# The first block of a projection in eight banks, with its value tiles in another order

## The chip, the cores and the metric

The kernel runs on the 8 cores of one Trainium2 chip, one program on all of them. Each core has TensorE (PE, matmuls into PSUM), VectorE (DVE), ScalarE (ACT), GpSimd (POOL) and SyncE (SP, which issues most of the transfers). The metric is the device time of the slowest core in microseconds. The cores do not talk to one another.

## The reference

One layer of an encoder over 2048 positions of width 1024, in float32: a norm, one projection into q, k, v and three convolution parts, attention with four heads and a relative bias, a short convolution, the output projection, and a gated feed-forward part. What matters here is the beginning:

```
u  = rms_norm(x, norm_mix_g)          # x: (2048, 1024)
q, k, v, b, c, h = split(u @ w_in)
attn = diff_attention(q, k, v, lam, rel_bias)
...
x = x + concat(attn, conv) @ w_out
x = x + SwiGLU(rms_norm(x))           # then a last rms_norm
```

## The kernel before

Each core holds 256 queries of its own, and makes the keys and values of all 2048 positions by itself. Every float32 operand is split into a high and a low part (`x_hi`, `x_lo` and so on), and every product is three matmuls: high by high, high by low, low by high (`PASSES`). High parts are made on ScalarE, low parts on VectorE (or, in places, GpSimd).

The positions come in 4 blocks of 512 (`BLOCKS`), the width of 1024 in 8 slices of 128 (`KT`). In a block, the keys of the four heads take 4 PSUM banks (`k_bank`) and 12 matmuls a slice; a value tile of 128 positions takes one bank and 3 matmuls a slice, and there are four tiles (0 to 3). Only two banks (`v_bank`) are for values. In the first block, nothing is in the chip yet: SP loads slice after slice of x, w_k and w_v, 256 KB each, and for each slice ScalarE makes `x_hi`, `wk_hi`, squares, `wv_hi`, VectorE `x_lo`, `wk_lo`, `wv_lo`, and GpSimd adds the squares up. TensorE takes a slice for the keys and for value tiles 0 and 1 as it comes; tiles 2 and 3 follow, each over all 8 slices (`values_of`). The norm is applied afterwards: the sums of squares become means on TensorE (`stats_of`), `rstd_col` on GpSimd, and a row spread over the partitions by TensorE (`spread_of`), by which VectorE scales the keys (`split_k`) and ScalarE and VectorE the values (`v_hi`, `v_lo`). The norm's weight `gain` is applied to x when it is split.

Between these, TensorE makes the relative bias in 5 chunks (`bias_chunk`) in banks 6 and 7 in turn, and ScalarE copies each out (`keep_bias`). Banks 6 and 7 also hold the means and the spread row.

Every engine runs its own list of instructions in the order in which the code stands, and waits on semaphores; nothing is reordered by a scheduler. So the order of ScalarE's list (`split_x`, `keep_row`, `v_hi`, `split_k`, `keep_bias`) decides what a wait of TensorE for one of them drags along.

Attention goes in 8 units (`UNITS`: four heads, two tiles of 128 queries): TensorE makes scores, VectorE adds the bias (`add_bias`), ScalarE takes exponentials, GpSimd mixes two of them (`mix`: a scale at L503 and a sum at L506 for each half, with `recip` from VectorE), TensorE turns the result in groups of 4 (`turn_group`), ScalarE and VectorE split it (`split_group`), and TensorE multiplies by the values. In the last two units VectorE has no bias to add any more, and makes the low parts of w_out there (`split_w_out`), which the output projection needs (`project_both`).

In the trace, L1237 is a matmul of the keys, L1245 of the values, L1260 a bias chunk, L1270 the means, L1279 the spread row; L863, L877 and L882 are `x_lo`, `wk_lo` and `wv_lo` of the first block.

Of the kernel before, what the change touches and what calls it, by code (L numbers as in the profile page):

```python
# [39 lines left out]
OWN_LOADS = 8  # L40
OWN_AHEAD = 6
V_FIRST = KEY_TILES // 2
W_OUT_SPLITS = {2: (0,), 3: (1,), 4: (2,), 5: (3,)}
CONV_GROUPS = 4
REL = SEQ + OWN
# [36 lines left out]
def build(nc, x_blocks, x_own_t, x_own, norm_mix_g, w_k, w_v, w_own, lambda_q1, lambda_k1, lambda_q2, lambda_k2, subln_g,  # L82
# [5 lines left out]
    with ExitStack() as kept:  # L88
# [41 lines left out]
        def at(offset, name, shape, dt=FP32):  # L130
            return nc.alloc_sbuf_tensor_at(name, shape, dt, offset=base + offset)
# [11 lines left out]
                  for i, X in enumerate((X0, X1))]  # L143
        k_scaled = at(STAGE, "k_scaled", [P, 2, BANK])
        k_part = [at(STAGE + 4 * K + 8 * K * n, f"k_{'hi' if n == 0 else 'lo'}", [P, HEADS, BANK], F32R) for n in range(2)]
        v_part = [at(STAGE + 20 * K + 8 * K * n, f"v_{'hi' if n == 0 else 'lo'}", [P, BLOCKS, ATT], F32R) for n in range(2)]
        sq = at(STATS, "sq", [P, 2, 2, BANK])
        acc = at(STATS + 8 * K, "acc", [P, BANK])
# [71 lines left out]
        z_bank = [banks[:, 4 + i].rearrange("p (k q) -> p k q", q=P) for i in range(Z_BANKS)]  # L220
        y_banks = (6, 7, 2, 3)

        def tile_bank(n):
            return banks[:, TILE_BANKS[n] if n < len(TILE_BANKS) else 4 + n % 4]

# [6 lines left out]
        first_loaded = sems("first_x_wk_and_k_heads_loaded_and_v_stored", KT)  # L232

        w_rows_loaded = sems("w_v_w_out_and_w_down_loaded", DOWN_SLOTS)
        first_squared, first_added = sem("first_squared"), sem("first_added")
        x_hi_ready, x_lo_ready, wk_hi_ready, wk_lo_ready, wv_hi_ready, wv_lo_ready = map(
            sem, ("x_hi_ready", "x_lo_ready", "wk_hi_ready", "wk_lo_ready", "wv_hi_ready", "wv_lo_ready"))
# [2 lines left out]
        k_done, k_scaled_ready, k_hi_ready, k_lo_ready, k_stored = map(  # L240
            sem, ("k_done", "k_scaled_ready", "k_hi_ready", "k_lo_ready", "k_stored"))
        v_done, v_hi_ready, v_lo_ready = map(sem, ("v_done", "v_hi_ready", "v_lo_ready"))
        v_pair_stored, V_BEFORE = first_loaded[4:6], 32
        xo_loaded, wo_loaded = sem("xo_loaded"), sems("wo_loaded", OWN_LOADS)
        xo_hi_ready, xo_lo_ready, wo_hi_ready, wo_lo_ready = map(sem, ("xo_hi_ready", "xo_lo_ready", "wo_hi_ready", "wo_lo_ready"))
# [39 lines left out]
        def _(sp):  # L285
# [7 lines left out]

            for kt in range(KT):
                sp.dma_start(x_raw[0][:, kt], x_blocks[0, :, kt]).then_inc(first_loaded[kt], 16)
                sp.dma_start(wk_raw[:, kt], w_k[:, kt]).then_inc(first_loaded[kt], 16)
                if kt == 0:
                    sp.dma_start(gain[:, :], norm_mix_g).then_inc(gain_loaded, 16)
                sp.dma_start(wv_raw[:, kt], w_v[:, kt]).then_inc(w_rows_loaded[kt], 16)
            for up in (0, N_BUCKETS):  # L300
                sp.dma_start(rel_wide[up:up + N_BUCKETS, 0:HEADS], rel_bias).then_inc(rel_loaded, 16)
# [238 lines left out]
        def _(act):  # L540
# [29 lines left out]
                nc.scalar.activation(wo[own_slot(n)][0][:, :, :], wo_raw[own_slot(n)][:, :, :], ACT.Copy).then_inc(wo_hi_ready, 1)  # L570


            act.wait_ge(consts_set, 1)
            nc.scalar.activation(lam_exp[:, 0:1], mean_col[:, :], ACT.Copy).then_inc(lam_exped, 1)
            act.wait_ge(gain_loaded, 16)
            for kt in range(KT):
                act.wait_ge(first_loaded[kt], 32)
                nc.scalar.activation(x_part[0][0][:, kt], x_raw[0][:, kt], ACT.Copy, scale=gain[:, kt:kt + 1]).then_inc(x_hi_ready, 1)
                nc.scalar.activation(wk[0][:, kt], wk_raw[:, kt], ACT.Copy).then_inc(wk_hi_ready, 1)
# [29 lines left out]
            def v_hi(b, tt):  # L609
                n = 4 * b + tt  # L610
                if tt == 0:
                    act.wait_ge(rstd_ready, b + 1)
                if b and tt % 2 == 0:
                    act.wait_ge(v_pair_stored[tt // 2], V_BEFORE + 32 * b)
                act.wait_ge(v_done, n + 1)
                nc.scalar.activation(v_part[0][:, tt], v_bank[n % 2], ACT.Copy, scale=rstd_col[:, n:n + 1]).then_inc(v_hi_ready, 1)


            split_x(1, 0)
            keep_row(0)  # L620
            v_hi(0, 0)
            v_hi(0, 1)
            split_k(0)
            keep_bias(0)
            keep_bias(1)
            split_x(1, 1)
            v_hi(0, 2)
            keep_bias(2)
            split_x(1, 2)
            v_hi(0, 3)  # L630
            keep_bias(3)
            keep_bias(4)
            split_x(1, 3)
            act.wait_ge(lam_summed, 2)
# [220 lines left out]
        def _(dve):  # L855
# [86 lines left out]
            def v_lo(b, tt):  # L942
                n = 4 * b + tt
                dve.wait_ge(v_hi_ready, n + 1)
                nc.vector.scalar_tensor_tensor(v_part[1][:, tt], v_bank[n % 2], rstd_col[:, n:n + 1],
                                               v_part[0][:, tt].bitcast(FP32), ALU.mult, ALU.subtract).then_inc(v_lo_ready, 1)

            mean_of(0)
# [153 lines left out]
            for u in range(UNITS):  # L1102
                h, t = divmod(u, TILES)
                if t == 0 and h >= 2:
                    att_of(h - 2)
                for g in range(GROUPS):
                    if u == 0 and g == 0:
                        recip(1)
                    split_group(u, g)
                    if g == 1 and 0 < u < UNITS - 1:  # L1110
                        recip(u + 1)
                    if u == 0 and g == 0:
                        conv_tile(OWN_TILES - 1)
                    if u + 2 < UNITS:
                        add_bias(u + 2, g)
                    elif u + 2 == UNITS and g < GROUPS - 1:
                        split_w_out(g + 1)
                    if u + 3 == UNITS and g == GROUPS - 1:
                        split_w_out(0)
                    if g == 0 and t == 1 and h:  # L1120
                        head_mean_of(h - 1)
                    if u == 0 and g == 3:
                        conv_lo(CONV_GROUPS - 1)
                    if g == 1 and t == 0 and h >= 2:
                        att_lo(h - 2)
# [98 lines left out]

        @block.tensor
        def _(pe):
            def keys_kt(b, kt):
# [3 lines left out]
                for h in range(HEADS):  # L1231
                    if kt == 0 and b:
                        pe.wait_ge(k_scaled_ready, HEADS * (b - 1) + h + 1)
                    for n, (w, x) in enumerate(PASSES):
                        if b == 0 and kt == 0 and n == 0:
                            continue
                        last = nc.tensor.matmul(k_bank[h], wk[w][:, kt, h * P:(h + 1) * P], x_part[b % 2][x][:, kt],  # L1237
                                                start=(kt == 0 and n == 0), stop=(kt == KT - 1 and n == 2))
                    if kt == KT - 1:
                        last.then_inc(k_done, 1)  # L1240

            def values_kt(b, tt, kt):
                n = 4 * b + tt
                for i, (x, w) in enumerate(PASSES):
                    last = nc.tensor.matmul(v_bank[n % 2], x_part[b % 2][x][:, kt, tt * P:(tt + 1) * P], wv[w][:, kt],  # L1245
                                            start=(kt == 0 and i == 0), stop=(kt == KT - 1 and i == 2))
                if kt == KT - 1:
                    last.then_inc(v_done, 1)
# [32 lines left out]

            def values_of(b, tt):
                n = 4 * b + tt
                if n >= 2:
                    pe.wait_ge(v_lo_ready, n - 1)
# [31 lines left out]
            pe.wait_ge(wk_hi_ready, 1)  # L1317
            for h in range(HEADS):
                nc.tensor.matmul(k_bank[h], wk[0][:, 0, h * P:(h + 1) * P], x_part[0][0][:, 0], start=True, stop=False)
            for kt in range(KT):  # L1320
                if kt < KT - 1:
                    keys_kt(0, kt)
                if kt == KT - 2:
                    stats_of(0)
                if kt == KT - 1:
                    spread_of(0)
                    pe.wait_ge(x_lo_ready, KT)
                pe.wait_ge(wv_lo_ready, kt + 1)
# [46 lines left out]
            def score_piece(u, piece):  # L1375
# [2 lines left out]
                if 4 * u + piece >= 2:  # L1378
                    pe.wait_ge(bias_added, 4 * u + piece - 1)
                if t == 0 and half == 0:  # L1380
                    pe.wait_ge(k_loaded[h % 2][c], K_BEFORE + 16 * (h // 2 + 1))
# [294 lines left out]
```

## Time and profile before

| | |
|---|---|
| median of 3 runs | 544.42 us (542.9 to 544.61) |
| the profiled execution | 542.5 us, its span 540.7 us on the slowest core |
| spans of the 8 cores | 536.1 to 540.7 us |
| PE busy | 525.5 us (97% of the span) |
| DVE, ACT, POOL busy | 300.8, 256.7, 147.5 us |
| chain that ended last | PE 85%, DVE 4%, ACT 2%, DMA 2%, POOL 2% |

The rows come from one execution under the profiler; its own time, 542.5 us, lies a little under the median. A row of the timeline has the start and the duration in microseconds, the engine and the line, the operation with what it writes and reads, and in brackets the idle time of the engine just before it and what ended that. TensorE is busy nearly all of the time, so the places to look at are the few where it waits.

### The profile page before, as it was taken

To read this page: it belongs to the slowest core of one execution; us is meant where nothing else is said; L and a number is where in the kernel's file an instruction comes from. 1 tells how busy PE (TensorE), PEld (TensorE's weight loads), DVE (VectorE), ACT (ScalarE), POOL (GpSimd) and SP (SyncE) were. 2 spreads that over 40 slices of the span, in tenths; PEclk is the share of its full clock that TensorE was granted. 3 is DMA by queue.
4 is the path that set the end of the run, shared out by engine and by line. 5 is a ranking of instruction groups with operands and counts; after the bars stand their busy time and mean duration, and the time that the engine had idled before them with its cause. 6 is when DMAs were issued, how large, how long until landed. Compare 5 with 4: busy or idle time off the path is not lost.

```text
span 540.7 us, 6830 instructions; the slowest of 8 cores (536.1 to 540.7 us)
## 1 busy us (share of the span) xinstructions
PE 525.5 (97%) x2677; PEld 440.8 (82%) x2677; DVE 300.8 (56%) x403; ACT 256.7 (47%) x374; POOL 147.5 (27%) x112
## 2 busy tenths in 40 slices
PE   8799999999999999999999989999999999999995
PEld 7687788888888889999788878788888888888883
DVE  1966805754315354468979956726645545378231
ACT  4765504453113455555687828446344354276121
POOL 0521600527100221558789881220000000000000
PEclk9899999999999999999999999999999999999998
DMA  7990851380619859897978498149445554386111
GB/s 166 251 254 19 235 222 37 118 309 3 156 27 284 318 161 328 237 292 239 316 239 233 122 280 299 76 165 319 176 162 196 221 199 156 155 300 180 65 39 39
DMA packets 42391, 102.67 MB, mean 190 GB/s; under 512 B 4020, under 2 KB 20404, under 8 KB 37684
## 3 DMA queue, kind: packets, MB, share of 16 engines
q1 hardware_dynamic: 42072, 101.72, 58.7%
q10 hardware_dynamic: 288, 0.52, 0.3%
q8 instruction: 21, 0.34, 0.2%
q14 instruction: 10, 0.08, 0.1%
HBM read 84.37 MB, written 17.86 MB: 189 GB/s over the span
## 4 chain that ended last, share of the span: by engine, by line
PE 85%; DVE 4%; issue 4%; ACT 2%; DMA 2%; POOL 2%; SPq 0%; POOLq 0%; DVEq 0%
PE banks L1556 22%; PE banks L1245 16%; PE banks L1237 16%; PE banks L1581 8%; PE banks L1358 8%; PE banks L1384 4%; PE banks L1409 3%; PE banks L1434 2%; DMA wk_raw<-in_w_k 2%; PE banks L1395 2%; DVE exp L1021 1%; PE banks L1565 1%; DVE a_t_lo L1034 1%; ACT exp L680 1%; DVE w_out_lo L1083 1%
## 5 line engine op out<-in xcount | busy, mean ns | idle before, releaser
L1556 PE MATMUL banks<-gate_up_hi,z_t_hi 128*128 128x512 f32 x176 | 70.6, 401 | 0.0
L1556 PE MATMUL banks<-gate_up_hi,z_t_lo 128*128 128x512 f32 x176 | 69.0, 392 | 0.0
L1556 PE MATMUL banks<-gate_up_lo,z_t_hi 128*128 128x512 f32 x176 | 68.8, 391 | 0.0
L1134 DVE TENSOR_TENSOR gate_up_lo<-gate_up_raw,gate_up_hi 128x2048 fp32r<-128x2048 f32 x21 | 48.1, 2291 | 31.1 <-ACT gate_up_hi L781 31.1
L863 DVE SCALAR_TENSOR_TENSOR x_lo<-x_raw,gain,x_hi 128x512 fp32r<-128x512 f32 x32 | 41.7, 1333 | 21.2 <-ACT sq L551 16.0
L1237 PE MATMUL banks<-x_hi,wk_hi 128*128 128x512 f32 x124 | 49.6, 400 | 3.0 <-DVE wk_lo L877 3.0
L534 POOL TENSOR_TENSOR row_rstd<-row_mean,neg_half 128x1 f32<-128x1 f32 x4 | 2.2, 549 | 180.3 <-DVE row_mean L1218 178.1
L1245 PE MATMUL banks<-wv_hi,x_hi 128*128 128x512 f32 x128 | 51.2, 400 | 0.0
L1237 PE MATMUL banks<-x_lo,wk_hi 128*128 128x512 f32 x128 | 50.8, 397 | 0.2 <-DVE x_lo L863 0.2
L1237 PE MATMUL banks<-x_hi,wk_lo 128*128 128x512 f32 x128 | 50.9, 398 | 0.0
L1245 PE MATMUL banks<-wv_lo,x_hi 128*128 128x512 f32 x128 | 50.2, 392 | 0.0
L1245 PE MATMUL banks<-wv_hi,x_lo 128*128 128x512 f32 x128 | 50.2, 392 | 0.0
L781 ACT ACTIVATE gate_up_hi<-gate_up_raw 128x2048 fp32r<-128x2048 f32 x22 | 42.0, 1914 | 9.3 <-DMA gate_up_raw<-in_w_gate_up 9.3
L506 POOL TENSOR_TENSOR exp<-exp,exp 128x1024 f32<-128x1024 f32 x16 | 40.2, 2510 | 1.3
L1556 PEld LDWEIGHTS banks<-gate_up_hi,z_t_lo 128*128 128x128 f32 x176 | 33.0, 188 | 7.3
L1556 PEld LDWEIGHTS banks<-gate_up_lo,z_t_hi 128*128 128x128 f32 x176 | 33.1, 188 | 6.5
L1556 PEld LDWEIGHTS banks<-gate_up_hi,z_t_hi 128*128 128x128 f32 x176 | 33.1, 188 | 6.4
L823 ACT ACTIVATE hid_t_hi<-banks 128x256 fp32r<-128x256 f32 x22 | 8.5, 385 | 61.1 <-PE banks L1565 61.1
L1358 PE MATMUL banks<-xo_hi,w_own_hi 128*128 128x258 f32 x128 | 36.2, 283 | 0.0
L1358 PE MATMUL banks<-xo_lo,w_own_hi 128*128 128x258 f32 x128 | 36.1, 282 | 0.0
L1358 PE MATMUL banks<-xo_hi,w_own_lo 128*128 128x258 f32 x128 | 36.1, 282 | 0.0
L1581 PE MATMUL banks<-w_down_hi,hid_t_hi 128*128 128x512 f32 x88 | 34.7, 395 | 0.0
(166 smaller groups left out, 1210.8 us busy)
## 6 DMA issues: line engine op xcount, KB each, us to landing
gate_up_raw<-in_w_gate_up SPq DMA_DIRECT2D x22, 1024.0 KB, 7.6
w_down_raw<-in_w_down SPq DMA_DIRECT2D x22, 512.0 KB, 5.4
w_own_raw<-in_w_own SPq DMA_DIRECT2D x16, 512.0 KB, 6.8
k_stacked<-k_stacked SPq DMA_DIRECT2D x8, 1024.0 KB, 11.9
x_raw<-in_x_blocks SPq DMA_DIRECT2D x12, 512.0 KB, 7.9
window<-bias_vectors SPq DMA_DIRECT2D x4, 1088.0 KB, 9.6
k_stacked<-k_hi SPq DMA_DIRECT2D x8, 512.0 KB, 5.3
k_stacked<-k_lo SPq DMA_DIRECT2D x8, 512.0 KB, 7.0
```

Source lines behind the costliest of these rows:

```text
L506: nc.gpsimd.tensor_tensor(exp_0[u % 3][:, keys], exp_0[u % 3][:, keys], exp_1[u % 2][:, keys], ALU.add).then_inc(mixed_ready, 1)
L781: nc.scalar.activation(gu[c % 3][0][:, four], gu_raw[c % 3][:, four], ACT.Copy).then_inc(gu_hi_ready, 1)
L863: nc.vector.scalar_tensor_tensor(x_part[b % 2][1][:, kt], x_raw[b % 2][:, kt], gain[:, kt:kt + 1], x_part[b % 2][0][:, kt].bitcast(FP32), ...
L1134: nc.vector.tensor_tensor(gu[c % 3][1][:, four], gu_raw[c % 3][:, four], gu[c % 3][0][:, four].bitcast(FP32), ALU.subtract).then_inc(gu_lo ...
L1237: last = nc.tensor.matmul(k_bank[h], wk[w][:, kt, h * P:(h + 1) * P], x_part[b % 2][x][:, kt], start=(kt == 0 and n == 0), stop=(kt == KT ...
L1245: last = nc.tensor.matmul(v_bank[n % 2], x_part[b % 2][x][:, kt, tt * P:(tt + 1) * P], wv[w][:, kt], start=(kt == 0 and i == 0), stop=(kt ...
L1358: last = nc.tensor.matmul(bank[:, 0:HALO], wo[own_slot(n)][w][:, kt], xo[x][:, kt], start=(kt == 0 and i == 0), stop=(kt == KT - 1 and i = ...
L1384: last = nc.tensor.matmul(scores[piece % 2][:, b * BANK:(b + 1) * BANK], q_st[n][:, c, h, t * P:(t + 1) * P], k_st[h % 2][:, c, half * HAL ...
L1395: last = nc.tensor.transpose(turned[g % 2][:, i], exp_0[u % 3][:, kt * P:(kt + 1) * P], identity[:, :])
L1409: last = nc.tensor.matmul(o_bank[:, 0:OWN], v_head[v][:, kt], a_t[a][:, kt], start=(kt == 0 and n == 0), stop=(kt == KEY_TILES - 1 and n = ...
L1556: last = nc.tensor.matmul(banks[:, idx % 4], z_t[z][:, kt, t * P:(t + 1) * P], gu[c % 3][w][:, kt], start=(kt == 0 and i == 0), stop=(kt = ...
L1581: last = nc.tensor.matmul(banks[:, y_banks[2 * t + half]], hid_t[h][:, f, t * P:(t + 1) * P], wd[slot][w][:, half * BANK:(half + 1) * BANK ...
```

## The change

The norm's weight is no longer loaded by SP behind the first slice of w_k, but by ScalarE, as its first instruction. The first slice of w_k has a semaphore of its own, so ScalarE can split x before w_k is there.

In the first block all four value tiles get banks: tiles 0 and 1 take banks 6 and 7, tiles 2 and 3 the two banks `v_bank`. TensorE takes slices 0 to 3 (`SLICED`) for the keys and all four tiles; then tile 0 over slices 4 to 7, tile 1 likewise, the means, the keys head by head over slices 4 to 7, with the spread row and bias chunks between them, and tiles 2 and 3 over slices 4 to 7. Since banks 6 and 7 are wanted for the means and the spread row, ScalarE first copies tiles 0 and 1 out (`move_v` into `v_unscaled`). ScalarE's list for the first block changes its order a little.

At the end of attention, VectorE's `recip` of the last unit and the low parts of w_out change places with the splits of the turned groups. A count that TensorE waits for before the scores of a head follows from the new semaphore.

```diff
+SLICED = 4
...
+        def value_bank(n):
+            return banks[:, 6 + n] if n < 2 else v_bank[n % 2]
...
-                sp.dma_start(wk_raw[:, kt], w_k[:, kt]).then_inc(first_loaded[kt], 16)
-                if kt == 0:
-                    sp.dma_start(gain[:, :], norm_mix_g).then_inc(gain_loaded, 16)
+                sp.dma_start(wk_raw[:, kt], w_k[:, kt]).then_inc(first_loaded[kt] if kt else first_wk_loaded, 16)
...
+            nc.scalar.dma_start(gain[:, :], norm_mix_g).then_inc(gain_loaded, 16)
...
+            def move_v(n):
+                act.wait_ge(v_done, n + 1)
+                nc.scalar.activation(v_unscaled[:, n], value_bank(n), ACT.Copy).then_inc(v_moved, 1)
+
+            move_v(0)
+            move_v(1)
             split_x(1, 0)
-            keep_row(0)
             v_hi(0, 0)
             v_hi(0, 1)
+            keep_row(0)
             split_k(0)
             keep_bias(0)
+            split_x(1, 1)
             keep_bias(1)
-            split_x(1, 1)
             v_hi(0, 2)
             keep_bias(2)
             split_x(1, 2)
+            keep_bias(3)
             v_hi(0, 3)
-            keep_bias(3)
             keep_bias(4)
...
-                    if g == 1 and 0 < u < UNITS - 1:
+                    if g == 1 and 0 < u < UNITS - 2:
                         recip(u + 1)
...
-                    elif u + 2 == UNITS and g < GROUPS - 1:
-                        split_w_out(g + 1)
+                    elif u + 2 == UNITS and g == 0:
+                        split_w_out(1)
+                        recip(UNITS - 1)
+                    elif u + 2 == UNITS and g == GROUPS - 1:
+                        split_w_out(2)
+                    elif u + 1 == UNITS and g == 0:
+                        split_w_out(3)
...
-            for kt in range(KT):
-                if kt < KT - 1:
-                    keys_kt(0, kt)
-                if kt == KT - 2:
-                    stats_of(0)
-                if kt == KT - 1:
-                    spread_of(0)
-                    pe.wait_ge(x_lo_ready, KT)
+            for kt in range(SLICED):
+                keys_kt(0, kt)
                 pe.wait_ge(wv_lo_ready, kt + 1)
-                for tt in range(2):
+                for tt in range(4):
                     values_kt(0, tt, kt)
-            keys_kt(0, KT - 1)
+
+            def rest_of_values(tt):
+                for kt in range(SLICED, KT):
+                    pe.wait_ge(x_lo_ready, kt + 1)
+                    pe.wait_ge(wv_lo_ready, kt + 1)
+                    values_kt(0, tt, kt)
+
+            def rest_of_keys(h):
+                for kt in range(SLICED, KT):
+                    keys_kt(0, kt, (h,))
+
+            rest_of_values(0)
+            rest_of_values(1)
+            pe.wait_ge(v_moved, 1)
+            stats_of(0)
+            rest_of_keys(0)
+            pe.wait_ge(v_moved, 2)
+            spread_of(0)
+            rest_of_keys(1)
             bias_chunk(0)
+            rest_of_keys(2)
             bias_chunk(1)
-            values_of(0, 2)
+            rest_of_keys(3)
             bias_chunk(2)
-            values_of(0, 3)
+            rest_of_values(2)
             bias_chunk(3)
+            rest_of_values(3)
             bias_chunk(4)
```

TensorE's list where the last keys of the first block end, before (`onehot` and `rel_stacked` are the operands of a bias chunk, `x_hi_57` the high part of the block's x):

```order
L1237 MATMUL banks<-x_hi_57,wk_hi 128x512
L1237 MATMUL banks<-x_lo_58,wk_hi 128x512
L1237 MATMUL banks<-x_hi_57,wk_lo 128x512
L1260 MATMUL banks<-onehot,rel_stacked 128x512 [waits mean_ready,rel_lo_ready,rel_hi_ready]
L1260 MATMUL banks<-onehot,rel_stacked 128x512 [waits row_ready]
L1245 MATMUL banks<-wv_hi,x_hi_57 128x512 [waits v_lo_ready]
```

and the same place now, the last three matmuls of head 3 and what follows them:

```order
L1260 MATMUL banks<-x_hi_57,wk_hi 128x512 [waits wk_lo_ready,x_lo_ready]
L1260 MATMUL banks<-x_lo_58,wk_hi 128x512
L1260 MATMUL banks<-x_hi_57,wk_lo 128x512
L1283 MATMUL banks<-onehot,rel_stacked 128x512 [waits bias_kept]
L1268 MATMUL banks<-wv_hi,x_hi_57 128x512 [waits wv_lo_ready,x_lo_ready]
L1268 MATMUL banks<-wv_lo,x_hi_57 128x512
```

The first two bias chunks have moved up between the heads, and the third, which waits for a copy of ScalarE, now stands directly behind the last keys and ahead of value tile 2.

VectorE's list in units 6 and 7 of attention, before (`a_t_lo` is the low part of a turned group, `recip` that of the last unit, `w_out_lo` a low part of w_out):

```order
L1034 TENSOR_TENSOR a_t_lo<-banks,a_t_hi 128x4x128 [waits group_hi]
L1083 TENSOR_TENSOR w_out_lo_148<-w_out_raw_138,w_out_hi_147 128x1024 [waits wp_hi_ready]
L1034 TENSOR_TENSOR a_t_lo<-banks,a_t_hi 128x4x128 [waits group_hi]
L1028 RECIPROCAL recip<-exp_sum 128x1 [waits exp_ready]
L1083 TENSOR_TENSOR w_out_lo_150<-w_out_raw_139,w_out_hi_149 128x1024 [waits wp_hi_ready]
L1078 TENSOR_TENSOR mixed_lo<-att_m,mixed_hi 128x256 [waits att_hi_ready]
L1034 TENSOR_TENSOR a_t_lo<-banks,a_t_hi 128x4x128 [waits group_hi]
L1083 TENSOR_TENSOR w_out_lo_152<-w_out_raw_140,w_out_hi_151 128x1024 [waits wp_hi_ready]
```

and now:

```order
L1052 TENSOR_TENSOR a_t_lo<-banks,a_t_hi 128x4x128 [waits group_hi]
L1101 TENSOR_TENSOR w_out_lo_149<-w_out_raw_139,w_out_hi_148 128x1024 [waits wp_hi_ready]
L1046 RECIPROCAL recip<-exp_sum 128x1 [waits exp_ready]
L1052 TENSOR_TENSOR a_t_lo<-banks,a_t_hi 128x4x128 [waits group_hi]
L1096 TENSOR_TENSOR mixed_lo<-att_m,mixed_hi 128x256 [waits att_hi_ready]
L1052 TENSOR_TENSOR a_t_lo<-banks,a_t_hi 128x4x128 [waits group_hi] x2
L1101 TENSOR_TENSOR w_out_lo_151<-w_out_raw_140,w_out_hi_150 128x1024 [waits wp_hi_ready]
L1052 TENSOR_TENSOR a_t_lo<-banks,a_t_hi 128x4x128 [waits group_hi]
L1101 TENSOR_TENSOR w_out_lo_153<-w_out_raw_141,w_out_hi_152 128x1024 [waits wp_hi_ready]
```

The reciprocal stands one group earlier, and two of the four low parts of w_out stand two groups later.

## Rows read from the trace of the kernel before

**Rows 1.** The cores: span and mean granted TensorE clock.

```profile
core 3: 539.8 us, clock 0.997
core 4: 540.7 us, clock 0.993
```

**Rows 2.** Chain of waits, core 4, first block: start us, us, engine, line.

```profile
16.30 4.41 PE banks L1237 x12
...
41.33 0.79 PE banks L1270 x8
...
43.60 0.54 PE banks L1279 x4
...
45.53 2.72 PE banks L1237 x12
48.26 0.66 PE banks L1260 x2
48.92 5.68 PE banks L1245 x24
54.59 0.42 PE banks L1260
...
60.72 0.54 PE banks L1260 x2
```

**Rows 3.** Timeline and table, core 4; table ends in clock, DMA share, GB/s.

```profile
16.30 0.47 PE L1237 MATMUL banks<-x_hi,wk_hi 128*128 128x512 f32 x1 [2.96 <-DVE wk_lo L877]
...
18.00:20.00 2.00, 2.00 (x6) 1.62 (x5) 2.00 (x2) 2.00 (x5) 1.11 (x2) 0.50 0.99 283
```

**Rows 4.** Timeline, core 4, VectorE: the low part of slice 7 of w_v.

```profile
36.88 0.68 DVE L882 TENSOR_TENSOR wv_lo<-wv_raw,wv_hi 128x512 fp32r<-128x512 f32 x1
```

**Rows 5.** Timeline, core 3: slice 1, slice 7, block 1's first matmul.

```profile
13.85 1.75 DVE L877 TENSOR_TENSOR wk_lo<-wk_raw,wk_hi 128x512 fp32r<-128x512 f32 x1
...
37.43 0.68 DVE L882 TENSOR_TENSOR wv_lo<-wv_raw,wv_hi 128x512 fp32r<-128x512 f32 x1
...
59.01 0.50 PE L1237 MATMUL banks<-x_hi,wk_hi 128*128 128x512 f32 x1
```

**Rows 6.** Timeline, core 4: last head's keys scaled and split, two bias copies.

```profile
50.55 0.69 DVE L893 TENSOR_TENSOR k_scaled<-banks,rstd_row 128x512 f32<-128x512 f32 x1
...
51.28 0.63 ACT L607 ACTIVATE k_hi<-k_scaled 128x512 fp32r<-128x512 f32 x1 [0.76 <-DVE k_scaled L893]
51.82 1.05 ACT L594 ACTIVATE bias_sb<-banks 4x512 f32<-4x512 f32 x2
```

**Rows 7.** Timeline, core 4, end of attention: GpSimd, VectorE, TensorE's wait.

```profile
303.17 1.20 POOL L503 TENSOR_SCALAR exp<-exp,recip,ratio 128x1024 f32<-128x1024 f32 x1
304.45 2.42 POOL L506 TENSOR_TENSOR exp<-exp,exp 128x1024 f32<-128x1024 f32 x1
...
313.33 2.27 POOL L503 TENSOR_SCALAR exp<-exp,recip,ratio 128x1024 f32<-128x1024 f32 x1 [0.66 <-DVE recip L1028]
...
315.35 1.32 DVE L1083 TENSOR_TENSOR w_out_lo<-w_out_raw,w_out_hi 128x1024 fp32r<-128x1024 f32 x1
...
315.69 3.20 POOL L506 TENSOR_TENSOR exp<-exp,exp 128x1024 f32<-128x1024 f32 x1
...
318.94 1.09 PE L1395 MATMUL banks<-identity,exp 128*128 128x128 f32 x8 [1.63 <-POOL exp L506]
```

**Rows 8.** Timeline, core 4: SP's issue of the norm vector, ScalarE's wait.

```profile
1.64 0.42 SPq L298 DMA_DIRECT2D gain<-in_norm_mix_g  x1
...
7.06 0.72 ACT L578 ACTIVATE x_hi<-x_raw,gain 128x512 fp32r<-128x512 f32 x1 [4.83 <-DMA gain<-in_norm_mix_g]
```

**Rows 9.** Table, cores 4 and 1, and core 1's slice 7 in the timeline.

```profile
4.00:8.00 4.00, 4.00 (x23) 3.95 (x22) 0.00 (x0) 0.94 (x2) 0.00 (x0) 1.00 0.96 130
...
4.00:8.00 4.00, 4.00 (x24) 4.00 (x24) 0.59 (x1) 1.94 (x4) 0.00 (x0) 1.00 0.96 270
...
31.13 0.68 DVE L882 TENSOR_TENSOR wv_lo<-wv_raw,wv_hi 128x512 fp32r<-128x512 f32 x1
```

More of the change, by code:

```diff
@@ L145, in build @@
         k_part = [at(STAGE + 4 * K + 8 * K * n, f"k_{'hi' if n == 0 else 'lo'}", [P, HEADS, BANK], F32R) for n in range(2)]
+        v_unscaled = at(STAGE + 28 * K, "v_unscaled", [P, 2, ATT])
         v_part = [at(STAGE + 20 * K + 8 * K * n, f"v_{'hi' if n == 0 else 'lo'}", [P, BLOCKS, ATT], F32R) for n in range(2)]
@@ L234, in build @@
         w_rows_loaded = sems("w_v_w_out_and_w_down_loaded", DOWN_SLOTS)
+        first_wk_loaded = sem("first_wk_loaded")
         first_squared, first_added = sem("first_squared"), sem("first_added")
@@ L242, in build @@
         v_done, v_hi_ready, v_lo_ready = map(sem, ("v_done", "v_hi_ready", "v_lo_ready"))
+        v_moved = sem("first_values_moved_out_of_their_bank")
         v_pair_stored, V_BEFORE = first_loaded[4:6], 32
@@ L576, in _ @@
             for kt in range(KT):
-                act.wait_ge(first_loaded[kt], 32)
+                act.wait_ge(first_loaded[kt], 32 if kt else 16)
                 nc.scalar.activation(x_part[0][0][:, kt], x_raw[0][:, kt], ACT.Copy, scale=gain[:, kt:kt + 1]).then_inc(x_hi_ready, 1)
+                if kt == 0:
+                    act.wait_ge(first_wk_loaded, 16)
                 nc.scalar.activation(wk[0][:, kt], wk_raw[:, kt], ACT.Copy).then_inc(wk_hi_ready, 1)
@@ L615, in v_hi @@
                 act.wait_ge(v_done, n + 1)
-                nc.scalar.activation(v_part[0][:, tt], v_bank[n % 2], ACT.Copy, scale=rstd_col[:, n:n + 1]).then_inc(v_hi_ready, 1)
+                source = v_bank[n % 2]
+                if n < 2:
+                    act.wait_ge(v_moved, n + 1)
+                    source = v_unscaled[:, n]
+                nc.scalar.activation(v_part[0][:, tt], source, ACT.Copy, scale=rstd_col[:, n:n + 1]).then_inc(v_hi_ready, 1)
+            def move_v(n):
[3 more added lines that the diff above has]
+            move_v(1)
             split_x(1, 0)
-            keep_row(0)
             v_hi(0, 0)
             v_hi(0, 1)
+            keep_row(0)
             split_k(0)
             keep_bias(0)
+            split_x(1, 1)
             keep_bias(1)
-            split_x(1, 1)
             v_hi(0, 2)
@@ L944, in v_lo @@
                 dve.wait_ge(v_hi_ready, n + 1)
-                nc.vector.scalar_tensor_tensor(v_part[1][:, tt], v_bank[n % 2], rstd_col[:, n:n + 1],
+                source = v_unscaled[:, n] if n < 2 else v_bank[n % 2]
+                nc.vector.scalar_tensor_tensor(v_part[1][:, tt], source, rstd_col[:, n:n + 1],
                                                v_part[0][:, tt].bitcast(FP32), ALU.mult, ALU.subtract).then_inc(v_lo_ready, 1)
@@ L1226, in _, with keys_kt @@
         def _(pe):
-            def keys_kt(b, kt):
+            def keys_kt(b, kt, heads=range(HEADS)):
                 pe.wait_ge(x_lo_ready, KT * b + kt + 1)
@@ L1230, in keys_kt @@
                     pe.wait_ge(wk_lo_ready, kt + 1)
-                for h in range(HEADS):
+                for h in heads:
                     if kt == 0 and b:
@@ L1244, in values_kt @@
                 for i, (x, w) in enumerate(PASSES):
-                    last = nc.tensor.matmul(v_bank[n % 2], x_part[b % 2][x][:, kt, tt * P:(tt + 1) * P], wv[w][:, kt],
+                    last = nc.tensor.matmul(value_bank(n), x_part[b % 2][x][:, kt, tt * P:(tt + 1) * P], wv[w][:, kt],
                                             start=(kt == 0 and i == 0), stop=(kt == KT - 1 and i == 2))
@@ L1283, in values_of @@
                 n = 4 * b + tt
-                if n >= 2:
-                    pe.wait_ge(v_lo_ready, n - 1)
+                pe.wait_ge(v_lo_ready, n - 1)
                 for kt in range(KT):
@@ L1380, in score_piece @@
                 if t == 0 and half == 0:
-                    pe.wait_ge(k_loaded[h % 2][c], K_BEFORE + 16 * (h // 2 + 1))
+                    pe.wait_ge(k_loaded[h % 2][c], (K_BEFORE if h % 2 or c else K_BEFORE - 16) + 16 * (h // 2 + 1))
                 for b in range(2):
```

## The prediction

> **What bounds the kernel now.** I read the core spans first: 536.1 to 540.7 us, with core 4 the slowest and core 3 close behind at 539.8 [rows 1]. Then the chain of waits: on core 4 from 16.30 us to the start of attention it is TensorE on TensorE, 12 matmuls in 2.72 us (0.227 each) with nothing between them [rows 2]. In such a stretch an edit can gain only at TensorE's first and last waits, and can lose anywhere by putting a new one in. The wait list and timeline show two waits that count. The first is at 16.30: TensorE sat idle 2.96 us until the low part of slice 1 of w_k was made, and then ran at a granted clock of 0.50 in 18 to 20 us [rows 3]; the first 12 matmuls took 4.41 instead of 2.72 us, so the drop cost 1.7. The second is at 318.94, 1.63 us until GpSimd had the first half of the last unit mixed [rows 7]. Behind the output projection the wait list has no wait of TensorE, so what is won or lost at either place arrives at the end.
>
> **First block: the need for slice 7 comes earlier.** No matmul is added: before and after, the first block has 192 of them, 24 per slice of 8 (12 for keys, 3 for each of four value tiles). What moves is when the last slice is needed. Before, each slice gives 18 matmuls at once and tiles 2 and 3 (48 matmuls) come behind all of it; slice 7 was first touched at about 42.1 us, behind the means that end at 41.33 + 0.79 [rows 2], 4.5 us after its last low part was ready (36.88 + 0.68 = 37.56 [rows 4]). Now slices 0 to 3 give 24 each, and then tile 0 is carried to its end: after 9 more matmuls TensorE needs slices 7 of x and w_v. From the start of slice 1 (16.3) that is 3 x 24 + 9 = 81 matmuls, 18.4 us: 34.7. The slice is ready at 37.56. So on core 4 about 2.9 us of new waiting stand there, where the gap at slice 1 shrinks (six more matmuls, 1.4 us, lie in slice 0).
>
> So the block was bound by the arrival of slice 1, and is now bound by that of slice 7. Behind it come 192 - 96 - 9 = 87 matmuls, 19.7 us; means 0.79, spread 0.54, bias chunks 0.66 + 0.42 + 0.54 [rows 2]; and 0.24 because 24 matmuls of the value tiles took 5.68 instead of 5.44: 22.9 us. On core 4 that ends at 60.5 against 61.27 (60.72 + 0.54). Core 3 is the other kind: its slice 1 was there at 15.60 and slice 7 at 38.11, and it began block 1 at 59.01 [rows 5]; there the same sum gives 61.0, 2.0 later, after a stall of 38.1 - 34.0 = 4.1 us.
>
> **The bias chunk behind the last keys.** Before, two bias chunks stood between the keys and tile 2, and the third behind tile 2 (24 matmuls, 5.68 us). Now the third chunk follows the keys of head 3 directly, and it reuses the bank that ScalarE empties with the first `keep_bias`, which stands behind `split_k`, behind the high part of head 3. That part needs VectorE's scaled keys, and those the matmuls that TensorE has just issued. Queued behind the waiting chunk is the whole rest of TensorE's program. Its price is the chain of before: scaled keys of the last head start 50.55, high part 51.28 to 51.91, first of two copies done at 51.82 + 0.5 = 52.35 [rows 6]: 1.8 us and two hand-overs, 1.9. Nothing covers it; tile 2 would, but stands behind. It can be longer if VectorE has not caught up: it makes 2 low parts of x, 2 of v, 2 of k and 3 scaled heads first, 6 us at 0.69 each [rows 6], and has 12 us between the means and the last keys (48 matmuls, spread row, two chunks). Hardly shorter, so 1.7 to 3. The later bias copies have 12 matmuls (2.7 us) over them, against 0.5 + 2.4 us of ScalarE work: covered. With it block 1 starts at 62.4 on core 4 (+1.1) and 62.9 on core 3 (+3.9).
>
> **The other edits at the start.** The two `move_v` copies (some 0.65 us each, like the high part of a key head [rows 6]) lie under matmuls: the first beside tile 1's 12, the second beside 12 keys. The norm vector was issued at 1.64 and ScalarE waited for it until 7.06 [rows 8]. On its own queue it is early, and the first matmuls may start up to 0.8 us sooner; but slice 0 is followed by a wait for slice 1 in any case, so that is worth nothing. For slice 7 its bounds are zero and the slot that SP saves, 0.42 us and the step to the next; the transfers of core 4 are packed (0.96 busy from 4 to 8 us [rows 9]), so I take 0.2. The Trainium skill says in "DMA: Bandwidth & Descriptors", "Issuing engines are not separate DMA queues", that another issuing engine saves only the time of issuing, since all share the 16 DMA engines; the share of 0.96 agrees. By that rule the second rival below could not happen; the rows alone leave it open.
>
> **The clock.** The new stall at slice 7 is 4.1 us on core 3; the 2.96 us on core 4 were followed by the half clock. Ends: 0 and 1.7. Core 3's mean clock of 0.997 says that its own gap of before passed without a drop, core 4's 0.993 that its did not [rows 1]. As 4.1 is above the gap that did, I take the 1.7.
>
> **The end of attention.** VectorE's `recip(7)` stood behind a low part of the turned scores, now ahead of it: 0.6 us. GpSimd's first half of the last unit waited 0.66 for it, then took 2.27 for the scale beside `w_out_lo` (1.20 elsewhere) and 3.20 for the sum beside the next one (2.42 elsewhere) [rows 7]. Both of these VectorE instructions move behind: 0.6 + 1.07, and up to 0.78 more. That is 1.7 to 2.4 against a gap of 1.63: it closes, and 1.6 is gained, on every core alike. What is late next is the third `w_out_lo`, now behind two groups, at about 316, and wanted by the third projection, 1.1 us of transposes behind 317.3 (318.94 - 1.63); it takes 1.3, or more where GpSimd holds it up, so some 0.1 at most. Bounds: 0.6 if the two engines hold each other up as before, 1.63.
>
> **Sum.** Core 3: 539.8 + 3.9 - 0.2 + 1.7 - 1.6 = 543.6. Core 4: 540.7 + 1.1 - 0.2 + 1.7 - 1.6 = 541.7. The slowest counts: 543.6 against 540.7, +2.9. The profiled execution took 542.5 for a span of 540.7, so it becomes 545.4, 1.0053 times; on the median 544.42 that is 547.3.
>
> **Rivals.** *The stall leaves the clock alone.* Core 3 went through its gap at slice 1 without a drop, which speaks for it; then 541.9 for the span, +1.2: 545.6. *The last slice comes early.* The norm vector's small transfer lies third in SP's queue; core 4 moved 130 GB/s from 4 to 8 us, core 1 270 [rows 9]. If it is this transfer that holds up the late cores, its removal gives them core 1's supply, whose slice 7 was ready at 31.81 [rows 9], 6 us sooner than core 3's; then slice 1 bounds the block: on core 3 15.6 + 168 x 0.227 + 2.95 + 0.24 + 1.9 = 58.8, 0.2 less than before, core 4's drop is gone, and with 1.6 from attention the slowest is at 538.0: 541.7. It decides from a slice 7 that is 3 us earlier on the late cores. Against it: core 1 had the same transfer in the same place. *The clock falls twice*, at slice 7 and at the bias chunk: 1.7 more, 549.0. Against it is that 1.9 us is below the gap that showed a drop. The Trainium skill, "TensorE: Matmul & The Clock Gate", "What's actually happening", says that the slow clock is the default and that activity lifts it; the fall to 0.50 behind 2.96 us of idling agrees [rows 3]. By this each new idle stretch is at risk, and it speaks against a change that makes two of one.
>
> **Numbers.** Forecast 0.48; no drop 0.24; early slice 0.14; two drops 0.14. A measurement of this kernel tells 0.3% (1.6 us) from no change. The forecast and the two drops are slower (0.62), no drop is within (0.24), the early slice is faster (0.14). The range leaves out the early slice and the far end of the two drops: 542.6 to 549.8; the slower cases alone hold 546.1 to 549.8.
>
> **What would show it.** On the late cores a TensorE wait of 2.5 to 4 us for a low part of slice 7, at about 34 us, with a dip of the clock behind it; a wait of about 1.9 us for ScalarE's bias copy near 54; no wait for GpSimd near 317, with the scale at about 1.2 us; block 1 starting 1 to 4 us later on the late cores. I am wrong if slice 7 is ready before 35 us on every core, or if the third bias chunk starts without a wait.

## The result, and the profile after

The changed kernel takes 548.19 us (median of 14 runs, 544.38 to 550.35) against 544.42: the ratio is 1.0076, with a 95% interval of 1.0056 to 1.0096. It is slower by 4.1 us (0.76% of 544.42), against 2.9 forecast. All ratios compare only the runs in which no core fell to a lasting lower clock, so 1.0076 is not the quotient of the two medians, and e10 below, with two such runs, has no ratio. The profiled execution took 547.08 us; its cores, with span and mean granted clock:

```profile
core 0: 545.3 us, clock 0.994
...
core 3: 543.6 us, clock 0.990
core 4: 544.5 us, clock 0.991
...
core 7: 537.4 us, clock 0.993
```

Core 0 is now the slowest; it took 539.1 us before. The busy time of the engines has hardly moved, so the loss is waiting. The page after, parts 1 and 4 (a page shows the slowest core, so core 0 here and core 4 before):

```profile
PE 526.0 (96%) x2677; PEld 440.5 (81%) x2677; DVE 305.1 (56%) x403; ACT 258.3 (47%) x376; POOL 144.8 (27%) x112
...
PE 82%; SPq 5%; DMA 5%; issue 4%; ACT 2%; DVE 2%; POOLq 0%; POOL 0%; DVEq 0%
```

TensorE worked 526.0 us, 0.5 more than before, but its share of the chain that ended last fell from 85% to 82%. The list of TensorE's waits, core 0 (line, released by, us in total, times, longest):

```profile
PE banks L1470 <- DVE mixed_lo L1096: 2.6, 1, 2.6
PE banks L1268 <- DVE wv_lo L899: 2.0, 2, 1.2
PE banks L1283 <- ACT bias_sb L602: 1.9, 1, 1.9
...
PE banks L1260 <- DVE wk_lo L894: 1.5, 1, 1.5
PE banks L1293 <- ACT v_unscaled L632: 1.0, 1, 1.0
```

Three of these were forecast (slices 1 and 7, the bias chunk); the last head's low part and `v_unscaled` were not. Of the 2.0 us for `wv_lo`, 0.8 belong to slice 0 (at 12.19 us) and 1.2 to slice 7 (at 36.55). Where each core lost its time is told by the start of block 1. First matmul of block 1, before and after, on core 0:

```profile
59.56 0.50 PE L1237 MATMUL banks<-x_hi,wk_hi 128*128 128x512 f32 x1
```

```profile
65.71 0.50 PE L1260 MATMUL banks<-x_hi,wk_hi 128*128 128x512 f32 x1
```

Core 0 is 6.15 us late there and 6.2 at the end, so its loss is that of the first block: behind it, what it gains (no wait for GpSimd any more) and what it loses (2.6 us for `mixed_lo`) cancel. Cores 2 and 7, whose wait for `mixed_lo` is 0.2 us, are 4.4 and 3.8 us late there and only 1.5 and 1.3 at the end. On core 4 block 1 starts at 61.64 after 61.20, only 0.4 later, but the core ends 3.8 later: its loss lies behind.

**The first block.** The third bias chunk waits as computed, and the clock falls behind it. Chain of waits, core 0, and under it the table of that stretch (clock, DMA share, GB/s at the end):

```profile
52.15 3.00 PE banks L1260 x12
...
55.17 0.70 DVE k_scaled L910
...
55.90 0.63 ACT k_hi L615
56.53 0.49 ACT bias_sb L602
...
57.06 0.50 PE banks L1283
57.56 4.53 PE banks L1268 x12
...
62.50 2.97 PE banks L1268 x12
```

```profile
58.00:60.00 2.00, 2.00 (x6) 0.50 0.99 211
```

From the last keys through scaled keys, high part and bias copy: the steps of [rows 6] one after the other, 1.92 us in TensorE's timeline, the same on all eight cores. The 12 matmuls behind took 4.53 us, at half clock (1.2 instead of 2.4 GHz) in 58 to 60 us; on the eight cores this group took 4.31 to 4.54.

**The end of attention.** What answers to [rows 7], GpSimd on core 4:

```profile
313.60 1.20 POOL L508 TENSOR_SCALAR exp<-exp,recip,ratio 128x1024 f32<-128x1024 f32 x1
314.88 2.44 POOL L511 TENSOR_TENSOR exp<-exp,exp 128x1024 f32<-128x1024 f32 x1
317.32 2.17 POOL L508 TENSOR_SCALAR exp<-exp,recip,ratio 128x1024 f32<-128x1024 f32 x1
```

The first half of the last unit no longer waits for `recip` (0.66 before) and takes 1.20 + 2.44 us instead of 2.27 + 3.20; TensorE's wait of 1.63 is gone on every core. The scale of the second half now runs beside a `w_out_lo` (VectorE, 316.77 to 318.41 us) and takes 2.17, but nobody waits for it. But a new wait stands ahead of the last projection. Timeline of core 4 after, ScalarE and TensorE, with the table:

```profile
337.01 1.91 ACT L798 ACTIVATE gate_up_hi<-gate_up_raw 128x2048 fp32r<-128x2048 f32 x1 [3.05 <-DMA gate_up_raw<-in_w_gate_up]
340.45 1.91 ACT L798 ACTIVATE gate_up_hi<-gate_up_raw 128x2048 fp32r<-128x2048 f32 x1 [1.53 <-DMA gate_up_raw<-in_w_gate_up]
342.27 0.40 ACT L716 ACTIVATE mixed_hi<-att_m 128x256 fp32r<-128x256 f32 x1
```

```profile
343.27 0.47 PE L1470 MATMUL banks<-w_out_hi,mixed_hi 128*128 128x512 f32 x1 [3.87 <-DVE mixed_lo L1096]
```

```profile
344.00:346.00 2.00, 2.00 (x6) 0.50 0.10 37
```

ScalarE's `att_hi` of the last head (line 716) stands in its program behind the two gate-and-up copies, and these now wait for their load. Before, core 4 ran both copies from 333.43 us without waiting and `mixed_hi` at 339.95, and TensorE waited 0.2. Now it waits 3.87, and the clock falls behind it. On the eight cores the wait is 0.2 to 3.9, and behind the waits of up to 2.6 us the clock stays.

### The profile page after: what moved, and what is told of

Its sections match the earlier page's. It is cut to its first block, busy times and chain, and to the rows that moved or that the text cites. A ratio compares the mean times of both kernels' runs of the same rounds, so it can differ in the third digit from the quotient of the medians.

```text
span 545.3 us, 6862 instructions; the slowest of 8 cores (537.4 to 545.3 us)
## 1 busy us (share of the span) xinstructions
PE 526.0 (96%) x2677; PEld 440.5 (81%) x2677; DVE 305.1 (56%) x403; ACT 258.3 (47%) x376; POOL 144.8 (27%) x112
## 4 chain that ended last, share of the span: by engine, by line
PE 82%; SPq 5%; DMA 5%; issue 4%; ACT 2%; DVE 2%; POOLq 0%; POOL 0%; DVEq 0%
PE banks L1592 22%; PE banks L1260 14%; PE banks L1268 14%; PE banks L1617 8%; PE banks L1394 8%; PE banks L1420 5%; PE banks L1445 4%; DMA gate_up_raw<-in_w_gate_up 3%; PE banks L1470 2%; PE banks L1431 2%; DMA onehot_raw<-in_bucket_onehot 2%; SPq L304 2%; SPq L303 2%; SPq L302 1%; PE banks L1601 1%
## 5 line engine op out<-in xcount | busy, mean ns | idle before, releaser
L880 DVE SCALAR_TENSOR_TENSOR x_lo<-x_raw,gain,x_hi 128x512 fp32r<-128x512 f32 x32 | 43.8, 1399 | 20.9 <-ACT sq L556 17.5
L1394 PE MATMUL banks<-xo_hi,w_own_lo 128*128 128x258 f32 x128 | 36.1, 282 | 0.0
L1394 PE MATMUL banks<-xo_lo,w_own_hi 128*128 128x258 f32 x128 | 36.1, 282 | 0.0
```

The lines of the kernel that those rows point to most:

```text
L880: nc.vector.scalar_tensor_tensor(x_part[b % 2][1][:, kt], x_raw[b % 2][:, kt], gain[:, kt:kt + 1], x_part[b % 2][0][:, kt].bitcast(FP32), ...
L1394: last = nc.tensor.matmul(bank[:, 0:HALO], wo[own_slot(n)][w][:, kt], xo[x][:, kt], start=(kt == 0 and i == 0), stop=(kt == KT - 1 and i = ...
```

## The experiments

Ratios are to the kernel before, with 95% intervals.

| run | edit | ratio |
|---|---|---|
| e1_att_only | before, with the attention edit alone | 0.9995 (0.9980 to 1.0009) |
| e9_block_only | changed, without the attention edit | 1.0105 (1.0081 to 1.0129) |
| e2_chunk_later | changed, bias chunks later | 1.0010 (0.9991 to 1.0030) |
| e5_filled | changed, idling filled | 1.0030 (1.0013 to 1.0047) |
| e3_sliced5 | changed, five slices | 1.0028 (1.0002 to 1.0053) |
| e6_att_first | changed, last head ahead of the splits | 1.0117 (1.0086 to 1.0148) |
| e11_rows_later | changed, rows' load later | 1.0031 (1.0011 to 1.0050) |
| e8_gain_on_sp | changed, norm vector on SP's queue | 1.0039 (1.0022 to 1.0056) |
| e12_best | four mends | 0.9959 (0.9941 to 0.9976) |
| e13_last | three mends, norm vector on SP's queue | 0.9933 (0.9912 to 0.9954) |

**The bias chunk and the clock.** e2 gives the chunk its cover back:

```diff
-            bias_chunk(2)
             rest_of_values(2)
-            bias_chunk(3)
+            bias_chunk(2)
             rest_of_values(3)
+            bias_chunk(3)
             bias_chunk(4)
```

> The changed kernel with the third bias chunk behind value tile 2, and the fourth behind tile 3, as before the change. Theory: the wait of 1.92 us for the first bias copy goes and with it the fall of the clock behind it (about 1.7 us): 3.6 us faster than the changed kernel, ratio to before about 1.001. Rival: the slow matmuls behind the wait have another cause (a load, VectorE or ScalarE lag), then only 1.9 us come back: 1.004. Second rival: the next wait takes their place (block 1 waits for its low parts anyway): 1.007.

It came out at 1.001 with no wait for the bias copy: 0.66% or 3.6 us less than the changed kernel, both terms together as the theory had it. e5 leaves the wait and takes away only the idling:

```diff
+            pe.wait_ge(k_scaled_ready, 1)
+            for _ in range(8):
+                nc.tensor.matmul(k_bank[0], wk[0][:, 0, 0:P], x_part[0][0][:, 0], start=True, stop=True)
             bias_chunk(2)
```

> The changed kernel with 8 matmuls of no use (128x512, about 0.227 us each, 1.8 us) ahead of the third bias chunk: the wait for the bias copy stays as long, but TensorE works through nearly all of it. Theory (the idling lets the clock fall): granted clock stays near 1.0 behind it, the next 12 matmuls take 2.75 instead of 4.5 us, 1.7 us faster than the changed kernel, ratio to before about 1.004. Rival (the slow matmuls have another cause): no change against the changed kernel, 1.0075, or slower where the fill outlasts the wait.

Chain and table of core 0 of e5, to be held against those of the changed kernel:

```profile
56.95 0.50 PE banks L1283
57.45 2.97 PE banks L1268 x12
```

```profile
58.00:60.00 2.00, 2.00 (x10) 1.00 0.95 201
```

The chunk starts as late (56.95 against 57.06), and the 12 matmuls behind it take 2.97 instead of 4.53 us at full clock: 1.56 us. The time fell by 0.46% (2.5 us), whose interval takes in the 1.7 expected. On all eight cores of e5 the clock stays at 1.00 behind the chunk. So the idling of TensorE caused the drop.

**Slice 7.** e3 takes one slice more for all four value tiles:

```diff
-SLICED = 4
+SLICED = 5
```

> The changed kernel with five slices instead of four taken by slice for all four value tiles: slice 7 is wanted 102 instead of 81 matmuls behind the start of slice 1, 4.8 us later. If the wait for slice 7 costs what the trace shows (0.3 to 2.2 us, and 1.7 of clock where it is over 2): it goes, 1 to 3 us faster than the changed kernel, ratio to before 1.002 to 1.006. If the slowest core is set by other things (slice 1, the bias chunk): no change, 1.0075. The wait at the third bias chunk should stay at 1.9 us or grow, as the keys of a head get shorter.

The wait for slice 7 is gone on all eight cores (the 0.9 and 0.2 us for `wv_lo` left on cores 0 and 3 stand at 12.47 and 10.36 us, at slice 0), and the time is 0.48% (2.6 us) less than the changed kernel's, as the first reading had it; the interval is wide. Not all of the 2.6 need be slice 7: the wait of 1.92 us at the bias chunk stayed on every core, but in this profile the clock fell behind it on four cores only. In the profile of the changed kernel the longest wait for a late slice of w_v was 2.2 us, in those of the seven other kernels with four slices 1.35 (e9) to 4.1 (e11, core 0); on core 4 of e8 slice 6 cost 1.4 and slice 7 another 2.9. How late slice 7 is differs from one execution to the next.

**The attention edit.** e1 puts it alone into the kernel before, e9 takes it out of the changed kernel; e1's core, which e9 reverses:

```diff
-                    if g == 1 and 0 < u < UNITS - 1:
+                    if g == 1 and 0 < u < UNITS - 2:
...
-                    elif u + 2 == UNITS and g < GROUPS - 1:
-                        split_w_out(g + 1)
+                    elif u + 2 == UNITS and g == 0:
+                        split_w_out(1)
+                        recip(UNITS - 1)
```

> The kernel before with the VectorE edit in attention alone. Prediction's accounting: the wait for GpSimd near 319 us goes and 1.6 us arrive at the end, ratio 0.997. Theory after the trace of the changed kernel: the wait goes, but the last head's low part now waits behind the gate-and-up splits, whose loads come no sooner; a wait of 1 to 4 us for the last mixed_lo appears ahead of the last projection, and nothing or little is left: ratio 0.999 to 1.003. Third possibility: those late loads belong to the changed first block, then the wait stays at 0.2 us here and the 1.6 us arrive.

> The changed kernel with VectorE's old order in attention, so the first block's edits (and the norm vector's queue) alone. If the attention edit gains 1.6 us that arrive, this is 1.6 us slower than the changed kernel: ratio to before about 1.0105. If that gain is given back at the last projection, it is level with the changed kernel: 1.0075, with the 1.6 us wait for GpSimd back near 325 us and the wait for the last mixed_lo at 0.2 us.

e1 lost the wait for GpSimd on every core and gained no measurable time (its interval excludes 0.997). Wait list, core 7 of e1, the slowest:

```profile
PE banks L1439 <- DVE mixed_lo L1078: 3.8, 1, 3.8
```

It is over 2 us on three cores and up to 1.0 on the five others; in e9, as before, it is 0.2 on all. So the edit itself brings it, not the later first block. How much of the 1.6 us is left inside the changed kernel is not settled: e9 came out at the 1.0105 that was expected if all of it arrives, 0.29% above the changed kernel, but with overlapping intervals. The first mend moved the last head ahead of the splits:

```diff
+            att_hi(HEADS - 1)
             split_gate_up(0, 0)
             split_gate_up(0, 1)
-            att_hi(HEADS - 1)
...
-            split_gate_up(0, 0)
             att_of(HEADS - 1)
             att_lo(HEADS - 1)
+            split_gate_up(0, 0)
             split_gate_up(0, 1)
```

> The changed kernel with the last head's normalisation (its high part on ScalarE, att_m and the low part on VectorE) ahead of the first gate-and-up splits. Theory: the wait for the last mixed_lo falls from 0.2 to 3.9 us to under 0.5 on every core, and the 1.6 us of the attention edit arrive: ratio to before about 1.003, 2.5 us better than the changed kernel. Rival: that stretch is bound by the transfers, and TensorE then waits as long for the gate-and-up parts a little later: 1.0075, with a new wait for gate_up_lo.

A miss: the wait for `mixed_lo` did go, and another took its place on all eight cores. Wait list, core 4 of e6:

```profile
PE banks L1484 <- DVE rows L1166: 3.4, 1, 3.4
```

VectorE's `add_rows`, which TensorE's transposes need, now stood behind two gate-and-up parts of 2.29 us each instead of one, and VectorE's idle time ahead of the last head, in which the first had been made, was wasted. In the changed kernel, what was late was the load. SP's queue before, and after, core 4 (start, us, issued transfers):

```profile
311.93 6.53 SPq L367 DMA_DIRECT2D w_out_raw<-in_w_out  x4
318.51 0.89 SPq L429 DMA_DIRECT2D rows<-in_x_own  x1
325.57 8.12 SPq L426 DMA_DIRECT2D gate_up_raw<-in_w_gate_up  x4
```

```profile
312.75 7.17 SPq L372 DMA_DIRECT2D w_out_raw<-in_w_out  x4
319.96 0.78 SPq L434 DMA_DIRECT2D rows<-in_x_own  x1
324.54 8.11 SPq L431 DMA_DIRECT2D gate_up_raw<-in_w_gate_up  x4
```

From w_out's issue to the gate-and-up's there were 13.6 us and are 11.8, but the bytes ahead of it are the same. Before, the busy share of core 4's DMA engines dipped to 0.64 in 326 to 328 us, around the start of the new load; after, it was 0.93 or more in every two microseconds from 318 to 330, which fits older transfers still running when the load was issued. e11 lets the rows, not wanted until the projection is done, go behind it:

```diff
             sp.wait_ge(bias_added, 4 * UNITS)
-            sp.dma_start(rows[:, :, :], x_own).then_inc(rows_loaded, 16)
...
             load_gate_up(0)
+            sp.dma_start(rows[:, :, :], x_own).then_inc(rows_loaded, 16)
```

> The changed kernel with the load of this core's rows (1 MB, wanted by add_rows after the output projection) issued behind the first gate-and-up load instead of ahead of it. Theory (the end of attention is bound by the supply: with the 1.6 us gone the gate-and-up load queues behind w_out and the rows): gate-and-up parts land up to 3 us sooner, ScalarE's waits of 2 to 3 and 1.5 us for them go, and the wait for the last mixed_lo falls under 1 us on every core; ratio to before 1.002 to 1.006. Rival: the rows have landed by then and hold nothing up: the waits stay, 1.0075. Second rival: TensorE then waits for the rows at add_rows, 1.0075 or worse.

ScalarE, core 4 of e11:

```profile
332.60 3.72 ACT L798 ACTIVATE gate_up_hi<-gate_up_raw 128x2048 fp32r<-128x2048 f32 x2
339.12 0.42 ACT L716 ACTIVATE mixed_hi<-att_m 128x256 fp32r<-128x256 f32 x1 [2.80 <-DVE att_m L1091]
```

Both copies run without a wait again, and the wait for `mixed_lo` is at most 0.2 us on all eight cores: 0.45% (2.5 us) less than the changed kernel. So where the wait stood, the edit's gain had been lost to a queue whose order was right only with the old gap.

**Smaller terms.** e8 moves the norm vector back, e4 puts `move_v(0)` and `move_v(1)` ahead of the copies of the bucket table and its selector on ScalarE:

```diff
-            nc.scalar.dma_start(gain[:, :], norm_mix_g).then_inc(gain_loaded, 16)
...
+                if kt == 0:
+                    sp.dma_start(gain[:, :], norm_mix_g).then_inc(gain_loaded, 16)
```

```diff
+            move_v(0)
+            move_v(1)
             act.wait_ge(rel_loaded, 64)
...
-            move_v(0)
-            move_v(1)
             split_x(1, 0)
```

> The changed kernel with the norm vector's load on SP's queue, third, where it was. Prediction: the queue is worth 0.2 us, so 0.2 us slower than the changed kernel at most: 1.0075 to 1.008. Rival of the prediction (this small transfer holds up the late cores): slice 7 comes later by up to 3 us on them and the wait for it grows: 1.010 to 1.014.

> The changed kernel with both copies of the value tiles ahead of the copies of the bucket table and its selector on ScalarE. Theory: the wait of the means for v_unscaled (0.98 us on core 0, 0.49 on core 6) is gone on every core. Rival: the copies are late because of the value tiles themselves, and the wait stays. The time should move by under 0.2%.

e8 came out at 1.0039, not slower than the changed kernel; its interval touches the other's at 1.0056. The queue brings no gain. In e4 no core waits for `v_unscaled`, but that shows little: in e3 and e8, without this edit, none does either. Its one run of 546.04 us is no comparison.

**Together.** e10 joins e3, e2 and e6; e12 joins e3, e2, e4 and e11; e13 is e12 without e4 and with e8.

> The changed kernel with three mends: five slices, the third and fourth bias chunk behind value tiles 2 and 3, and the last head's normalisation ahead of the gate-and-up splits. If the three costs (slice 7, bias chunk with clock, last mixed_lo) are separate and add up: 2 + 3.6 + 2 us under the changed kernel, about 3.5 us under the kernel before, ratio 0.993 to 0.995. If they share the slowest core's time only in part: 0.997 to 1.001.

> The changed kernel with all mends: five slices, third and fourth bias chunk behind value tiles 2 and 3, the copies of the value tiles ahead of the bucket table's on ScalarE, the rows' load behind the first gate-and-up load. Parts so far against the changed kernel: bias chunk 0.66% less, five slices 0.5% less. If they add up and the attention edit's 1.6 us arrive: ratio to before 0.992 to 0.996. If the slowest core is set by the arrival of slice 1 and by the end of attention anyway: 0.998 to 1.001.

> The version with all mends, but without the early copies of the value tiles (they put 1.8 us of waits for bias copies on every core, where the version without them had 0.4) and with the norm vector's load back on SP's queue. If the queue of that load is worth nothing: 1.4 us less than the version with all mends, ratio to before about 0.993. If its place on ScalarE's queue costs the 0.37% that the run with it on SP's queue suggested: about 0.990. If the slowest core is set by the arrival of slice 1: 0.996, as there.

e10 took 544.02 and 544.86 us in the two runs named above, level with the kernel before rather than 3.5 us under it; its trace has e6's wait of 3.4 us on every core. e12 beat the kernel before, at the upper edge of what was expected: with e4 the selector's copy (2.12 us on ScalarE) stands behind the value copies, and bias copies come late. Waits for them, core 0 of e12, then of e13:

```profile
PE banks L1283 <- ACT bias_sb L598: 1.8, 2, 1.3
```

```profile
PE banks L1284 <- ACT bias_sb L603: 0.4, 1, 0.4
```

e13 stands at 0.9933, 540.49 us: 1.4 us under e12, as these waits say, though the two intervals overlap, and its interval leaves out the 0.990 of a costly ScalarE queue. The Trainium skill, "DMA: Bandwidth & Descriptors", "Issuing engines are not separate DMA queues", has another issuer save the time of issuing alone; e8 and e13 agree, as neither lost time by SP's queue. From 1.0076 the three mends apart (0.66, 0.48 and 0.45%) make 0.992: inside e13's interval, so nothing here speaks against their adding up.

## Why the prediction was right or wrong

The direction and the total held (547.3 forecast, 548.19 measured). The sum behind them did not hold in every term.

- **Bias chunk, right.** 1.9 forecast, 1.92 on all cores, with nothing to cover it (e2).
- **Clock, wrong place.** The step "The clock" gave the drop to slice 7 and the rival of two drops doubted one behind the chunk, "1.9 us is below the gap that showed a drop". The reverse came: behind the chunk on all eight cores; at slice 7 on cores 1 and 3 alone, behind 2.16 and 2.08 us. The size, 1.7, was right (1.56 in e5), but not the choice by length: over the profiles of the seven kernels that keep this wait of 1.92 us, the clock fell behind it on 40 of 56 cores. Cores 1 and 3 did what the rival of two drops says.
- **Slice 7, too large for this execution.** Slice 7 was ready at 36.1 us on core 3 and 33.6 on core 4, not 38.1 and 37.6, and the waits were 0 to 2.2 instead of 2.9 to 4.1. The term took its ready times from one execution, and these move by several us; e3 prices the need for slice 7 at 2.6 us in the median at most, near the 2.9 used for core 4.
- **The early slice, wrong.** No supply like core 1's came to the late cores (core 0: 36.4), core 1 itself had its slice 7 at 34.5 us instead of 31.8, and without the new queue nothing was lost (e8).
- **`move_v`, missed.** "Lie under matmuls" counted their length, not what stands ahead of them on ScalarE. Timeline, core 0, ScalarE and TensorE:

```profile
38.37 0.31 ACT L596 ACTIVATE rel_stacked<-rel_wide 64x128 fp32r<-64x128 f32 x1 [3.75 <-DMA onehot_raw<-in_bucket_onehot]
38.59 2.11 ACT L597 ACTIVATE onehot<-onehot_raw 64x2304 fp32r<-64x2304 f32 x1
40.60 1.05 ACT L632 ACTIVATE v_unscaled<-banks 128x512 f32<-128x512 f32 x2
```

```profile
41.23 1.05 PE L1293 MATMUL banks<-mean_col,acc 128*128 128x1 f32 x8 [0.98 <-ACT v_unscaled L632]
```

  The selector's load was late, and TensorE's means paid 0.98 us on core 0 and 0.49 on core 6. Small in the sum, but on the slowest core.
- **0.24 for the value tiles, too small.** Every group of 12 behind a bias chunk takes some 0.25 us more than 2.72 (3.00 and 2.97 in the chain); there are four such groups, the sum counted one: 0.75 missing.
- **Attention, right at its place and wrong at the end.** The gap closed as computed. "Behind the output projection the wait list has no wait of TensorE, so what is won or lost at either place arrives at the end" failed: between the gap and the last projection stood the wait for `mixed_lo` with 0.2 us, and what kept it short was a load with little slack. A wait that is short today says nothing of the slack behind it.

That the total came out is luck in part. Core 3, on which it was summed, did end at 543.6 us, but by other terms: its block 1 began 6.7 us later, not the 5.4 of the sum (3.9 - 0.2 + 1.7), and 2.9 instead of 1.6 came back behind. The slowest was core 0, for which nothing had been summed. Too large a stall at slice 7 and, on core 0, a gain that did not arrive cancelled each other in part; a total that comes out is no proof of its terms.

## What to carry to other kernels

Where a gap is closed, look at what was loading during it: list the transfers queued between the gap and the next use, in order of need, and price those that lose the gap's time. Cover is counted from what stands ahead of an instruction on its engine, not from its own length. A short stall in a busy TensorE can cost nearly as much again by the clock (1.92 and 1.56 us here); matmuls of no use in its place gave that back in e5.

## What the runs showed of the hardware

The length of an idle stretch does not tell whether the clock falls behind it. Timelines of the kernel before, cores 2, 3, at slice 1, and the table rows behind:

```profile
14.08 0.47 PE L1237 MATMUL banks<-x_hi,wk_hi 128*128 128x512 f32 x1 [2.55 <-DVE wk_lo L877]
...
15.74 0.47 PE L1237 MATMUL banks<-x_hi,wk_hi 128*128 128x512 f32 x1 [2.72 <-DVE wk_lo L877]
```

```profile
18.00:20.00 2.00, 2.00 (x11) 1.00 1.01 228
```

Core 2 fell to 0.50 in 16 to 18 us behind 2.55; core 3 (the last row) kept 1.00 behind 2.72, while 1.92 at the bias chunk was enough on all eight cores of the changed kernel. The same wait in the same place does not decide it either. Cores 0 and 2 of e3 at the bias chunk, each with the table row behind it:

```profile
56.08 0.50 PE L1283 MATMUL banks<-onehot,rel_stacked 64*128 64x512 f32 x1 [1.92 <-ACT bias_sb L602]
58.00:60.00 2.00, 2.00 (x9) 1.00 0.97 225
```

```profile
54.26 0.50 PE L1283 MATMUL banks<-onehot,rel_stacked 64*128 64x512 f32 x1 [1.92 <-ACT bias_sb L602]
56.00:58.00 2.00, 2.00 (x6) 0.50 0.96 212
```

Core 0 kept 1.00, core 2 fell. Behind this wait the clock fell on 8 of 8 cores in the changed kernel, 6 in e4, e6 and e11, 5 in e8 and e9, and 4 in e3. An idle stretch of 3.16 us at slice 7 (e2, core 2) left it at 1.00. So the drop behind such a wait is a chance to be priced. What decides it is not shown.

A full share of the 16 DMA engines does not mean the same bytes. Table of core 4 before, then after:

```profile
328.00:332.00 4.00, 4.00 (x34) 1.00 1.00 403
```

```profile
328.00:332.00 4.00, 4.00 (x34) 1.00 1.00 317
```

The same stretch at share 1.00 moved 403 and 317 GB/s. It is the stretch in which the late gate-and-up load moved, so part of core 4's 3.87 us may be this rate. Whether the other cores' loads make the difference was not tried.
